# Squares of five norms summed by a VectorE tree before one TensorE product with ones per half

### What is the reference?

```python
def _rmsnorm(x, g):
    xf = x.astype(jnp.float32)
    y = xf * lax.rsqrt(jnp.mean(xf * xf, axis=-1, keepdims=True) + EPS)
    return (y * g.astype(jnp.float32)).astype(x.dtype)

    hp = _rmsnorm(xp, g[0]) * (1.0 + sc_mp) + sh_mp        # before the mixer
    ...
    xp = xp + gt_mp * _rmsnorm(mp, g[1])                   # behind the mixer
    fp = _rmsnorm(xp, g[2]) * (1.0 + sc_fp) + sh_fp        # before the FFN
    xp = xp + gt_fp * _rmsnorm(_swiglu(fp, ...), g[3])     # behind the FFN
```

### Which lines change?

In the five norms built by `norm(nxt)`, the squares in hT are added in place on VectorE: chunks (0,1), (2,3), (4,5), (6,7) in pairs, and each pair sum onto the running sum, so that the total lies in chunk 7. That is seven additions of bf16 tiles per half. TensorE then makes a single product with ones from chunk 7, at step 12 for the first half and step 21 for the second, where before it made one product per chunk at steps 4 to 11 and 13 to 20. The first norm and the norm "p.0" keep `pre_stat`. The first two parts of the diff only name the new semaphore and are cut.

```diff
--- before.py
+++ after.py
...
@@ -459,6 +459,13 @@
                 if c == 7:
                     m.then_inc(*MM.up(("st",) + x))
 
+            def summed_stat(stg_, blk):
+                x = (stg_, "pre", blk)
+                b = open_in(pre_ring(stg_, blk), x)
+                pe.wait_ge(*HSUM.of(x + (7, 1)))
+                pe.matmul(b[:, 0:width(stg_[0], blk)], lhsT=ones, rhs=hT_t[stg_[0], blk][:, 7], start=True,
+                          stop=True).then_inc(*MM.up(("st",) + x))
+
             def norm(nxt):
                 prev = before(nxt)
                 bl = outs_of(prev)
@@ -467,10 +474,10 @@
                 last = nxt[2] == "e"
                 for k in range(1, (31 if len(bl) == 2 else 22)):
                     if not last:
-                        if 0 <= k - 4 < 8:
-                            pre_stat(nxt, k - 4, 0)
-                        if len(bl) == 2 and 0 <= k - 13 < 8:
-                            pre_stat(nxt, k - 13, 1)
+                        if k == 12:
+                            summed_stat(nxt, 0)
+                        if len(bl) == 2 and k == 21:
+                            summed_stat(nxt, 1)
                     yield
 
             def ffn_up(stg_, step):
@@ -1459,6 +1466,16 @@
                                          op0=ALU.mult, op1=ALU.add).then_inc(*XUP.up((prev, blk, c)))
                 tn.ended(n, XUP, (prev, blk, c))
 
+            def sum_square(nxt, blk, c):
+                x = (nxt, "pre", blk)
+                h = hT_t[nxt[0], blk]
+                if c % 2:
+                    dve.wait_ge(*SQ.of(x + (c,)))
+                    dve.tensor_tensor(out=h[:, c], in0=h[:, c], in1=h[:, c - 1], op=ALU.add).then_inc(*HSUM.up(x + (c, 0)))
+                if c in (3, 5, 7):
+                    dve.wait_ge(*HSUM.of(x + (c, 0)))
+                    dve.tensor_tensor(out=h[:, c], in0=h[:, c], in1=h[:, c - 2], op=ALU.add).then_inc(*HSUM.up(x + (c, 1)))
+
             def scale(nxt, blk, c):
                 g, x = nxt[0], (nxt, "pre", blk)
                 w = width(g, blk)
@@ -1491,6 +1508,10 @@
                     if two and 0 <= k - 9 < 8:
                         tail(nxt, 1, k - 9)
                     if not last:
+                        if 0 <= k - 4 < 8:
+                            sum_square(nxt, 0, k - 4)
+                        if two and 0 <= k - 13 < 8:
+                            sum_square(nxt, 1, k - 13)
                         if k == 13:
                             dve.wait_ge(*DVEC.of((LAYER[nxt[2]], 0 if nxt[2] == "a" else 1, "a", cd)))
                         if 0 <= k - 13 < 8:
```

More of the change, by code:

```diff
@@ L82 @@
 SIGS = ("mm", "sq", "acc", "hT", "qT", "kT", "sg", "sgd", "kTs", "hp", "bsum", "msb", "lnv", "rstd", "evA", "evD", "prod", "tn", "xup", "bias", "dvec",
-        "ca", "cap", "f0", "bbf", "fdc", "dcfix", "pT", "lnr", "rec", "oO", "stg", "xn", "xsq", "xln", "xrs", "xab", "xuv", "xu", "xsc",
+        "ca", "cap", "f0", "hsum", "bbf", "fdc", "dcfix", "pT", "lnr", "rec", "oO", "stg", "xn", "xsq", "xln", "xrs", "xab", "xuv", "xu", "xsc",
         "cst", "sct", "l_c", "l_g", "l_b", "l_s", "l_f", "l_xo", "l_xh", "l_dx", "l_bmc", "out")
@@ L144, in emit @@
         XN, XSQ, XLN, XRS, XAB, XUV, XU, XSC = (sig[n] for n in ("xn", "xsq", "xln", "xrs", "xab", "xuv", "xu", "xsc"))
-        HP, ACC, CAP, F0 = sig["hp"], sig["acc"], sig["cap"], sig["f0"]
+        HP, ACC, CAP, F0, HSUM = sig["hp"], sig["acc"], sig["cap"], sig["f0"], sig["hsum"]
         CST, SCT, SGD, KTS, BSUM = sig["cst"], sig["sct"], sig["sgd"], sig["kTs"], sig["bsum"]
```

### What does the profiler show before the change?

One profiled execution on the slowest core, in us unless ns is written; L12 is line 12 of the kernel. 1 busy time (PEld: TensorE's weight loads), 2 busy tenths in 40 slices (PEclk: granted clock), 3 DMA queues, 4 the chain that ended last, 5 costly groups with the idle time before them and its releaser, 6 DMA issues.

```text
span 1281.5 us, 21875 instructions; the slowest of 8 cores (1269.1 to 1281.5 us)
## 1 busy us (share of the span) xinstructions
PE 1187.0 (93%) x7239; PEld 602.6 (47%) x7359; DVE 577.2 (45%) x973; ACT 580.2 (45%) x1068; POOL 153.8 (12%) x272
## 2 busy tenths in 40 slices
PE   2898998999999999999989999999999999989994
PEld 1643444455544555555545544644434444434442
DVE  2536354454353564211654333936566533328114
ACT  2466653523544554112587646855545224343121
POOL 5000043110001011101000000011110000101100
PEclk9898999999999999999999999999999999989998
DMA  9997559786467478835645544558554343938991
GB/s 209 172 171 170 116 89 198 154 157 160 81 119 131 92 131 136 158 56 106 134 102 128 123 85 72 94 102 146 96 100 76 59 88 72 172 65 140 170 232 66
DMA packets 49114, 157.96 MB, mean 123 GB/s; under 512 B 5968, under 2 KB 12272, under 8 KB 48752
## 3 DMA queue, kind: packets, MB, share of 16 engines
q0 software_dynamic: 35760, 127.97, 58.0%
q1 hardware_dynamic: 13248, 28.58, 6.5%
HBM read 265.62 MB, written 14.68 MB: 219 GB/s over the span
## 4 chain that ended last, share of the span: by engine, by line
PE 80%; DMA 6%; issue 5%; ACT 5%; DVE 4%; POOL 0%; DVEq 0%; ACTq 0%; POOLq 0%; SPq 0%
PE ps L490 35%; PE ps L529 18%; PE ps L554 5%; PE ps L715 5%; PE ps L576 2%; PE ps L732 2%; DMA wm<-adaW 2%; PE ps L668 2%; DVE tn L1454 2%; DMA wd<-dW 1%; DMA w<-guW 1%; PE ps L431 1%; PE ps L647 1%; ACT pT_s L1336 1%; PE ps L689 1%
## 5 line engine op out<-in xcount | busy, mean ns | idle before, releaser
L490 PE MATMUL ps<-hT_p,w 128*128 128x512 bf16 x1305 | 304.1, 383 | 13.1 <-DMA w<-guW 3.9
L490 PEld LDWEIGHTS ps<-hT_p,w 128*128 128x128 bf16 x1344 | 126.7, 98 | 170.3 <-issue 31.3
L490 PE MATMUL ps<-hT_s,w 128*128 128x512 bf16 (+1 forms) x862 | 164.5, 344 | 5.5 <-ACT hT_s L1017 2.6
L529 PE MATMUL ps<-act_p,wd 128*128 128x512 bf16 x688 | 153.9, 379 | 0.9
L1103 ACT ACTIVATE sg<-ps 128x512 f32<-128x512 f32 (+1 forms) x110 | 61.0, 558 | 195.5 <-PE ps L490 186.9
L1078 ACT ACTIVATE sq<-ps 128x512 bf16<-128x512 f32 x100 | 57.1, 571 | 180.2 <-PE ps L529 140.9
L490 PEld LDWEIGHTS ps<-hT_s,w 128*128 128x128 bf16 x880 | 85.7, 98 | 77.5 <-issue 9.6
L1553 DVE TENSOR_TENSOR acc<-acc,sq 128x512 f32<-128x512 f32 (+1 forms) x59 | 39.4, 668 | 174.1 <-ACT sq L1078 174.1
L529 PEld LDWEIGHTS ps<-act_p,wd 128*128 128x128 bf16 x704 | 68.4, 98 | 81.2 <-issue 1.2
L1336 ACT ACTIVATE pT_s<-ps 128x512 bf16<-128x512 f32 x112 | 63.3, 597 | 55.2 <-DVE ps L1827 34.2
L1526 DVE TENSOR_TENSOR act_s<-sg,ps 128x512 bf16<-128x512 f32 (+1 forms) x66 | 40.1, 608 | 104.5 <-PE ps L490 94.8
(11 more groups left out here) (182 smaller groups left out, 1649.6 us busy)
## 6 DMA issues: line engine op xcount, KB each, us to landing
w<-guW POOLq DMA_DIRECT2D x75, 512.0 KB, 7.4
wd<-dW POOLq DMA_DIRECT2D x28, 704.0 KB, 8.3
w<-adaW POOLq DMA_DIRECT2D x28, 512.0 KB, 6.9
wm<-adaW POOLq DMA_DIRECT2D x20, 512.0 KB, 37.5
stage<-xtok_s SPq DMA_DIRECT2D x16, 512.0 KB, 8.9
w<-qkW POOLq DMA_DIRECT2D x16, 512.0 KB, 5.5
bm<-BM POOLq DMA_DIRECT2D x16, 384.0 KB, 7.3
wx<-guW POOLq DMA_DIRECT2D x11, 512.0 KB, 13.0
```

What stands on the lines that cost most here:

```text
L490: m = pe.matmul(b[:, 0:w], lhsT=wt[:, half, dc], rhs=hT_t[g, blk][:, dc], start=dc == 0, stop=dc == 7)
L529: m = pe.matmul(b[:, 0:w], lhsT=wt[:, fc], rhs=act_t[stg_][:, fc, cols(g, blk)], start=fc == 0, stop=fc == NFC - 1)
```

### How long did it take before?

| | |
|---|---|
| median of 3 runs | 1283.93 us (1283.52 to 1284.45) |
| profiled execution | 1283.08 us, span of its slowest core 1281.5 us |
| spans of the 8 cores | 1269.1 to 1281.5 us |
| granted clock of the cores | 0.982 to 0.986 |
| TensorE matmul busy | 1187.0 us, 93% of the span |
| VectorE busy | 577.2 us, 45% |
| ScalarE busy | 580.2 us, 45% |
| chain that ended last | 80% TensorE, 6% DMA, 5% issue, 5% ScalarE, 4% VectorE |

### What was expected?

TensorE was taken to bound nearly every stage, VectorE norm "p.1". 1283.9 + 6.5 ("p.1") - 2.8 (four other norms) = 1287.6 us, taken as 1287 since waits may overlap; range 1279 to 1293, slower 0.55.

### Did it help?

New time over old: 1.0097, so slower.

The changed kernel took 1298.89 us (median; the kernel before beside it 1283.93 us). The ratio is 1.0097, 95% interval 1.0076 to 1.0117, so the kernel is slower by about 12.5 us (9.8 to 15.0).

The account below looks back on a forecast made before the run.

Parts of the forecast that it names:

- The norm of this stretch: Norm "p.1", in q and v of the latent tokens: ends some 7 us later, perhaps 0.5 made up, so +6.5 us.
- The four other norms: Norms "s.0", "p.a", "s.a" and "s.1": save 9.3 us of products, less waits and additions, so -2.8 us.
- the first term: Norm "p.1", in q and v of the latent tokens: +6.5 us in the forecast total.
- the second alone: Norms "s.0", "p.a", "s.a" and "s.1" together: -2.8 us in the forecast total.
- One product with ones costs 0.216 us: All five changed norms, TensorE: 0.216 us per 512 columns, about 0.12 per 288; 63 removed make 12.3 us, all on the path.
- An addition takes 0.4 us: 63 additions added on VectorE: 0.4 us each, estimated between half the f32 form and all of it.
- The step behind the second half's sum: Norm "p.1", product of step 21: VectorE's step 20 ends at 833.0 instead of 827.4; TensorE stood there at about 825.9.
- the half microsecond that was to be made up behind it: Behind the second half's product in norm "p.1": perhaps 0.5 us of the some 7 us delay is made up.
- In the context's q, k, v the additions cost some 3 us: Norm "s.a": VectorE's copies already hold TensorE, and additions there cost some 3 us.
- In the FFN-down of the context about 2 us of waiting: Norm "s.0": VectorE reaches step 20 only after the last group's square and addition, about 2 us of waiting.
- In the FFN-up of the latent tokens the additions cost 1.5 us: Norm "p.a": VectorE's load per step roughly fills TensorE's time, so additions cost some 1.5 us.
- The last norm: Norm "s.1", in the last FFN-down of the context: no wait or cost named; kept counts a 1.5 us saving.

### Why was the prediction wrong in size and right in direction?

Forecast was a slower kernel by about 3 us (1287 us, 1279 to 1293); measured were 12.5 us (9.8 to 15.0), outside that range.

**The main cause.** The stretch in which the norm of the context after attention is woven into q and v of the latent tokens (eight groups of 512 columns, then 28 of 256) grew from 45.6 us to 55.6 us on every core. In the kernel before, VectorE worked there without a gap up to the second half's last updates, and TensorE already waited about a microsecond twice (0.86 and 1.03 us) for squares behind them. The additions delay VectorE's updates, and the one product that replaces eight lets TensorE go on only when the last of them is done: two waits of about 5 us, and matmuls at half clock (1.2 instead of 2.4 GHz) behind them. With the change in this norm alone the kernel was 0.68% slower (0.52 to 0.84) with +9.4 us in the stretch; with the change in the four other norms only, the stretch was at 45.6 us and the kernel 0.27% slower (0.15 to 0.39).

**Which steps failed.** Two terms of the sum. The norm of this stretch was to cost 6.5 us and cost 10.0: the forecast priced the waits and left out the half clock that they bring, 3.3 us. The four other norms were to save 2.8 us and saved nothing: their stretches add up to +1.6 us where they were changed alone and to +3.3 us in the changed kernel. With the first term alone put right the sum is about 1291 us, still in the range, and with the second alone 1292 to 1294, at its upper end; with both it is about 1295.5 to 1297, and the ratio makes it 1296.4. The mechanism of the main cost, and with it the direction, was forecast rightly.

**What the +10.0 us are made of.** VectorE's time alone, the additions done beside the eight products with nobody reading them: 50.3 us, +4.7. One product that waits, with TensorE kept busy in its idle time so that the clock stays up: 52.3 us, another +2.0, although products had been taken out. The half clock that the idle time brings: 55.6 us, another +3.3. The shares hold in this order of steps.

**Step by step:**

- *One product with ones costs 0.216 us, the 63 removed ones 12.3 us "all on the path".* The price is right (a merged row of eight took 1.89 us), the path is not. In the stretch above the removed products are worth nothing: TensorE only waited longer. In the FFN-down of the context the 2.4 us saved were there (TensorE 2.4 us ahead in front of the second half's sum) and were given back in one wait of 1.96 us for the addition and small ones behind it: -0.1 us in the end, and on three of the eight cores +1.5 to +2.0. Only the FFN-up of the latent tokens kept a part, 0.7 to 1.5 us of 3.0.
- *An addition takes 0.4 us.* Right: 0.42 us recorded, 0.33 us of VectorE's time where it is independent and 0.86 us for two that depend on each other, 2.9 us for seven (2.8 were forecast). The Trainium skill, "VectorE: DVE Perf Modes", section "The perf-mode tier table (the rule you actually need)", has tensor_tensor at twice the rate on bf16 in SBUF as on f32. The trace agrees: from 288 to 512 columns the bf16 form goes from 300 to 418 ns and the f32 form from 450 to 684 ns, so a column costs 0.53 ns against 1.04. About 150 ns of either do not depend on the columns, which is why one addition takes more than half the time of the f32 form.
- *The step behind the second half's sum comes 7 us later, and the stretch ends 6.5 us later.* Right for a TensorE at full clock: with unused products in the idle time that product came 39.3 us after the stretch began, where TensorE had stood before at about 32.3, and the stretch grew by 6.7. Of the half microsecond that was to be made up behind it, some 0.3 us came. **The step left out what the idle time does to the clock.** The granted clock was 0.54 in the 5 us behind the first wait and 0.50 around the end of the second, and that cost 3.3 us, taken back by giving TensorE 44 useless products. The Trainium skill, "TensorE: Matmul & The Clock Gate", section "What's actually happening", says that "the default state is throttled, and activity releases the throttle". The trace agrees: with TensorE idle for 5.1 us twice, the clock was at half for 13.2 us per core, and with the idle time filled for 0.4 us.
- *In the context's q, k, v the additions cost some 3 us, 0.6 us with the saved products taken off.* **Too small, the larger miss outside the main stretch:** the stretch grew by 3.5 us with 2.4 us of products taken out, so the added waits are about 5.9 us. TensorE waits there on core 2 for VectorE's copies out of PSUM, 4.3 us against 1.1 before, which is what the forecast named, and then 2.5 us for the sum itself, which it did not count. First the two lines of the kernel before, then those of the changed one:

```profile
PE ps L715 <- DVE stg L1757: 0.6, 1, 0.6
PE ps L732 <- DVE stg L1757: 0.5, 1, 0.5
```

```profile
PE ps L466 <- DVE hT_s L1477: 2.5, 1, 2.5
PE ps L739 <- DVE stg L1778: 2.2, 2, 1.6
PE ps L722 <- DVE stg L1778: 1.1, 1, 1.1
PE ps L739 <- DVE stg L1755: 1.0, 1, 1.0
```

  VectorE is full from 612 to 636 us in that trace, so every addition delays the copies behind it, and TensorE waits for the copies before it writes their banks again.
- *In the FFN-down of the context about 2 us of waiting for the second half's sum.* The wait is right, 1.96 us. What it did to the clock on three cores was left out here too.
- *In the FFN-up of the latent tokens the additions cost 1.5 us of the 3.0 saved.* Right within what was measured: -0.7 us in the changed kernel, -1.5 us where the norm after attention was left as it was.
- *The last norm, woven into the last FFN-down of the context, saves 1.5 us.* It did not: its stretch moved by +0.6 us, and by -0.2 with the change in all norms but the one after attention. TensorE waits there for weights of the FFN-down instead: 2.5 us per core in the changed kernel (mean of 8), 0.7 before, 1.9 and 2.1 in the two other kernels with this change in it, 0.6 and 1.3 in the two without. These added waits, 1.2 to 1.8 us, take up the 1.5 us saved.

On the middle core the first stretch, in whose code nothing was changed, was 2.5 us longer too. That stands in no sum above, and its cause stays open.

### What carries over to other kernels?

Work moved from the busiest engine to a half-idle one is priced by the stretch, not by the average: VectorE was busy 45% of the span, and had next to none free in the two stretches that decided. A reduction that other work can flow around (eight accumulated products, each waiting for its own chunk) was worth its extra instructions here against one that an in-order engine must wait for. A join of that kind might be put where its last input is surely there; no run here tried that. And idle time of TensorE can cost more than its length, here 3.3 us on top of the waits: look at the granted clock of the stretch, and add what runs at half clock behind it. Look at every core for it, as a median over the cores hid 1.5 to 2.0 us on three of eight, and the slowest core sets the time.

### What did the runs show of the hardware?

More work made the stretch shorter: 44 unused products of 512 columns took the stretch from 55.6 to 52.3 us, since with idle waits of 5.1 us the granted clock was at half for 13.2 us per core and without them for 0.4 us. With several waits of 0.5 to 1.2 us instead, in the kernel with the additions done beside the eight products, the granted clock stood at 1.00 through the stretch on six of eight cores. One wait of 1.96 us in the FFN-down of the context, behind 16 matmuls of two columns, was followed by half clock on ten of 24 cores (three kernels) and not on the other fourteen, and those ten needed 1.5 to 2.0 us more for the stretch. The slow clock of TensorE reaches other engines too: VectorE idled 1.09 us for a group that ran at half clock, and the next sum came 1.0 us later for it.

A bf16 addition of 512 columns is recorded with 0.42 us; the next instruction of VectorE starts 0.33 us behind its start if it is independent, and 0.52 us behind it if it needs its output.
